# Transposes for the samples' outputs, and another place for half of the state update

### What is the reference?

```python
S = S * gamma + k.T @ v          # state, (128, 256) per sample and head
o = q @ S                        # (256,) per sample and head
mu = mean(o); var = mean((o - mu) ** 2)
o = (o - mu) * rsqrt(var + EPS) * gn_g
```

### What does the change do?

The four fp32 matmuls with four columns of the identity become four transposes with the whole identity, which fill one PSUM bank; the copy picks the 16 columns that it needs out of it. The second half of a head's state update on VectorE comes right behind the first half, at the end of the head, no more behind the first rotation of the next head.

```diff
@@ TensorE, d_step
                 pe.wait_ge(oscen_ready, 2 * g + 2)
                 pe.wait_ge(sp_ready, g + 1)
                 for n in range(4):
-                    mm = pe.matmul(ST[:, 4 * n:4 * n + 4], scm[:, 128 * n:128 * n + 128], ident[:, 0:128:32],
-                                   start=True, stop=True)
+                    mm = pe.transpose(ST[:, 128 * n:128 * n + 128], scm[:, 128 * n:128 * n + 128], ident[:, :])
                 mm.then_inc(step_d, 1)
@@ VectorE, collect
-                src = ST[:, 0:16].rearrange("p (i t j) -> p t i j", i=2, t=2)
+                src = ST[:, :].rearrange("p (i t j r) -> p t i j r", i=2, t=2, j=4)[:, :, :, :, 0]
                 dst = o_t[:, :, TP:NT].rearrange("p t (i j) -> p t i j", i=2)
                 dve.tensor_copy(dst, src).then_inc(o_samples, 1)
@@ VectorE, head
             def head(h, first=False):
                 rotate(h, 0)
-                if not first:
-                    update_state(h - 1, 1)
                 split(h, 5 if first else 2)
                 rotate(h, 1)
@@
                 split(h, 7)
                 update_state(h, 0)
+                update_state(h, 1)
@@ VectorE, after the heads
-            update_state(H - 1, 1)
             for g in range(4):
                 w = WINDOWS[g]
                 split(8, 4 * g + 2)
```

### What does the profiler show before the change?

The page is one execution under the profiler, slowest core; times in us unless marked ns, Lnnn a source line. Parts: engine busy times, 40 slices in busy tenths (PEclk is TensorE's granted clock), DMA queues, the critical chain, the costliest instruction groups (busy, mean ns, idle before and its releaser), DMA issues.

```text
span 967.3 us, 18996 instructions
## 1 busy us (share of the span) xinstructions
PE 926.7 (96%) x7826; PEld 878.1 (91%) x7826; DVE 517.8 (54%) x677; ACT 418.6 (43%) x521; POOL 54.8 (6%) x38
## 2 busy tenths in 40 slices
PE   3777999999999999999999999999999999999997
PEld 1345999999999999999999999999999999999997
DVE  5421566666667656676555334444444444446664
ACT  3211465564655646454434443333343333444330
POOL 0000001011010110102122000000000000000000
PEclk9677999999999999999999999999999999999999
DMA  9999668585684857765554576476476576545535
GB/s 375 415 369 422 238 261 306 166 317 195 222 288 160 308 187 262 248 257 195 188 181 167 189 278 241 164 271 248 172 264 251 182 260 232 205 151 190 182 131 180
DMA packets 40872, 230.23 MB, mean 238 GB/s; under 512 B 8816, under 2 KB 12272, under 8 KB 13936
## 3 DMA queue, kind: packets, MB, share of 16 engines
q1 hardware_dynamic: 40816, 229.39, 65.1%
HBM read 217.16 MB, written 12.22 MB: 237 GB/s over the span
## 4 chain that ended last, share of the span: by engine, by line
PE 87%; DMA 6%; DVE 5%; ACT 1%; issue 1%; SPq 0%; DVEq 0%; ACTq 0%
PE bank L393 26%; PE bank L394 26%; PE bank L395 26%; DMA ada_ring<-ada 5%; PE bank L366 2%; DVE s_t L1071 2%; DVE w_lo L977 2%; PE bank L377 2%; PE bank L582 1%; PE bank L519 1%; DMA sel<-sel_in 1%; PE bank L544 1%; DVE raw L1308 0%; PE bank L385 0%; PE bank L520 0%
## 5 line engine op out<-in xcount | busy, mean ns | idle before, releaser
L393 PE MATMUL bank<-h_hi,w_hi 128*128 128x264 f32 x1504 | 434.3, 289 | 2.5 <-DVE w_lo L977 2.5
L394 PE MATMUL bank<-h_lo,w_hi 128*128 128x264 f32 x1504 | 427.8, 284 | 0.0
L395 PE MATMUL bank<-h_hi,w_lo 128*128 128x264 f32 x1488 | 421.9, 284 | 0.0
L977 DVE TENSOR_TENSOR w_lo<-raw,w_hi 128x2048 fp32r<-128x2048 f32 x133 | 304.3, 2288 | 188.5 <-PE bank L395 186.4
L393 PEld LDWEIGHTS bank<-h_hi,w_hi 128*128 128x128 f32 x1504 | 284.6, 189 | 11.2 <-DVE w_lo L977 5.9
L394 PEld LDWEIGHTS bank<-h_lo,w_hi 128*128 128x128 f32 x1504 | 284.9, 189 | 0.3
L395 PEld LDWEIGHTS bank<-h_hi,w_lo 128*128 128x128 f32 x1488 | 279.6, 188 | 0.0
L679 ACT ACTIVATE w_hi<-raw 128x2048 fp32r<-128x2048 f32 x134 | 256.1, 1912 | 17.2 <-PE bank L395 15.1
L366 PE MATMUL bank<-ada_ring,cpad 128*32 128x256 f32 x512 | 45.3, 498 | 31.5 <-DMA ada_ring<-ada 31.5
L393 PE MATMUL bank<-yb_hi,w_hi 128*128 128x264 f32 x256 | 72.8, 284 | 0.0
L393 PE MATMUL bank<-m_hi,w_hi 128*128 128x264 f32 x256 | 72.6, 284 | 0.0
(11 more groups left out here) (182 smaller groups left out, 889.7 us busy)
## 6 DMA issues: line engine op xcount, KB each, us to landing
raw<-stream SPq DMA_DIRECT2D x136, 1024.0 KB, 4.9
ada_ring<-ada SPq DMA_DIRECT2D x32, 1024.0 KB, 8.9
gate_ring<-ada SPq DMA_DIRECT2D x16, 1024.0 KB, 7.9
s_t<-sret SPq DMA_DIRECT2D x8, 1024.0 KB, 5.2
v_all<-v_dram SPq DMA_DIRECT2D x8, 1024.0 KB, 6.4
nret_s<-s_t SPq DMA_DIRECT2D x8, 1024.0 KB, 8.0
x_t<-xT SPq DMA_DIRECT2D x1, 2112.0 KB, 7.8
raw<-x_tok SPq DMA_DIRECT2D x1, 2048.0 KB, 7.7
```

Source lines behind the costliest of these rows:

```text
L393: pe.matmul(out, wh[:, cols], hi[:, k, :], start=(k == 0), stop=False)
L394: pe.matmul(out, wh[:, cols], lo[:, k, :], start=False, stop=False)
L395: mm = pe.matmul(out, wl[:, cols], hi[:, k, :], start=False, stop=(k == depth - 1))
L977: dve.tensor_tensor(lo, raw[:, c % 3, :], hi.bitcast(f32), ALU.subtract).then_inc(lo_ready, 1)
```

### What were the times without the change?

| | |
|---|---|
| time, median of 3 runs | 964.67 us (963.85 to 967.14) |
| profiled execution, its own time | 969.1 us |
| its span | 967.3 us |
| TensorE matmul busy | 926.7 us, 96% |
| TensorE weight load busy | 878.1 us, 91% |
| VectorE busy | 517.8 us, 54% |
| ScalarE busy | 418.6 us, 43% |
| share of the chain that ended last: TensorE, DMA, VectorE | 87%, 6%, 5% |

### What was expected?

TensorE was taken to bound the kernel where the change acts. Removed waits (2.5 to 3.5 us) plus cheaper turning (2.8 us) sum to 5.3 to 6.3 us: from 964.67 us to 959.0 us, range 956.5 to 962.0.

### Faster or slower?

New time over old: 0.9934, so faster.

The changed kernel takes 959.64 us (median of 6 runs, 957.90 to 961.01) against 965.90 us for the kernel before (6 runs, 963.67 to 969.02). The ratio is 0.9934, 95% interval 0.9910 to 0.9958: 0.66% faster, 6.4 us, with 4.1 to 8.7 us inside the interval. The forecast was a fall of 5.3 to 6.3 us. The profiled execution took 961.01 us, its span 959.1 us.

The account below looks back on a forecast made before the run.

Parts of the forecast that it names:

- What TensorE saves comes off the end: Head loop: TensorE's matmuls follow without a gap, only 2.5 us idle in seven w_lo waits, so its savings shorten the kernel.
- The second half of the state update fits into VectorE's idle stretch, and the low half is then in time: VectorE, heads 1 to 7: 2.40 us move into 4.58 us idle; w_lo ready near 388.7 us, before TensorE asks.
- The gain of that is 0.35 us a head as recorded, up to 0.5 us as the modelled ends hide some: TensorE's wait for w_lo after the sample products, seven heads: removing it saves 2.5 to 3.5 us.
- Four transposes instead of eight passes save 0.35 us a head, 2.8 us over eight: Turning of the samples' outputs on TensorE: 0.95 us falls to 0.60 us, as four transposes on v_t take.
- VectorE's strided copy costs the same: VectorE's copy behind the turning: reads the same 16 values a row at a stride, so no change in cost.
- The rival, TensorE meets the next thing not ready and gives most back: TensorE, 0.9 us earlier each head, waits for next weight unit or buffer; about 964 us; chance within 0.3% 0.13.

### Why was the prediction right, and where a step was off?

The forecast was 959.0 us, within 956.5 to 962.0 us; 959.64 us was measured. As a fall, 5.3 to 6.3 us were forecast, 6.4 us timed (interval 4.1 to 8.7), and 5.8 us lie behind the first sample product in the two traces. The main cause of the outcome is that TensorE bounds the head loop and that each head's period there fell by 0.78 us, 41.115 to 40.333 us, from two separate savings: 0.43 us by VectorE's order (alone: period 40.683 us, ratio 0.9968, interval 0.9954 to 0.9982) and 0.35 us by the transposes (alone: period 40.765 us, ratio 0.9981, interval 0.9966 to 0.9996).

- *What TensorE saves comes off the end: held.* In the trace after, TensorE is busy for all 282.80 us of the seven head periods, though its modelled ends hide a wait of some 0.12 us a head there (below). The converse was run: with each transpose done twice, the period rose again by 0.43 us.
- *The second half of the state update fits into VectorE's idle stretch, and the low half is then in time: held.* The idle time before the head's first rotation fell from 4.58 to 2.28 us, and TensorE's seven waits for w_lo, the low half of a weight unit, 2.5 us together, were gone. The 4.58 us stood in six of the seven heads; in the first it was 3.47 us, and 1.22 us were left there.
- *The gain of that is 0.35 us a head as recorded, up to 0.5 us as the modelled ends hide some: held.* By starts the samples' products and the wait behind them took 1.42 us (1.43 us in six heads) and then 1.00 us, so 0.43 us a head and 3.0 us over seven heads; the recorded idle time of 0.35 us understates a wait behind matmuls with modelled ends.
- *Four transposes instead of eight passes save 0.35 us a head, 2.8 us over eight: the size held, the way to it did not.* It came from busy times, 0.95 less 0.60 us. By starts the slot shrank by 0.45 us, 0.80 to 0.35 us, and about 0.1 us of that came back where the two matmuls of the norm's sum waited longer for osum_lo, the low half of the squares' sum, which GpSimd makes. That the net 0.35 us equals the forecast is luck: two omissions cancel. With GpSimd's squares of the prompt's columns moved ahead of its wait for the samples' outputs, the sum kept its beat and the period fell by a further 0.13 us, of which some 0.03 us had been lost before the change too.
- *VectorE's strided copy costs the same: held.* 0.175 us in both.
- *The rival, TensorE meets the next thing not ready and gives most back: it happened in kind, not in size.* What was not ready was the input of the norm's sum, and it took back 0.09 us of the 0.88 us (0.43 and 0.45) that were saved in each head ahead of it: the sum's stretch, from the product ahead of it to the one behind it, went from 0.40 to 0.49 us.

That a pass of 4 columns costs as much as one of 128 shows in the two runs with eight passes, 0.80 us with 4 columns and 0.79 us with 128, at a granted clock of 1.00. What remains common to the two is a weight load of 128 columns ahead of each pass. The Trainium skill, page "TensorE: Matmul & The Clock Gate", section "LDWEIGHTS (loading the stationary operand)", puts a load's time in ns at its columns over 1.2, which for 128 columns makes an estimate of 107 ns. The passes' spacing in the traces lies near it: 0.10 us between the starts of passes of 4 columns ((0.95 - 0.25) / 7, where 0.25 us is the last pass's own record), 0.11 us of passes of 128 ((1.04 - 0.27) / 7). The loads' own records last longer, 0.19 us ahead of passes of 4 columns and 0.14 us ahead of those of 128, and overlap the passes before them. The weight load as the cause is argued from the spacing; no run changed the load alone.

Why the sum waits longer with the transposes: its chain begins with VectorE's copy, which needs the turning's end, while TensorE's next product starts before that end. Before, the copy began 0.18 us after that product (397.98 and 397.80 us), with the transposes 0.29 us after it (390.13 and 389.84 us). With each transpose done twice, so with no pass saved, it was still 0.28 us (391.66 and 391.38 us), and the sum's stretch took 0.52 us. So it is not the saved passes that put the chain some 0.1 us further behind TensorE, but that VectorE's copy can start only later behind the next product when the turning is done by transposes. Before, the chain was already ending on the beat, and the sum lost only 0.03 us. Why the copy starts later is not shown.

### What carries over to other kernels?

Where one engine runs without gaps, price an edit by the starts of its instructions: the start before the slot to the start behind it; busy times and recorded idle time each missed about 0.1 us a head here, and a busy share of 100% did not rule out a wait. Small fp32 matmuls that only pick or turn data are counted in passes, so a transpose with one pass beats a matmul with two even if it writes 32 times the columns. Look also for work that sits between an engine's wake-up and its next urgent product; if the stretch before it is idle, moving the work costs nothing, and then ask which other chain was ending on the beat.

### What did the runs show of the hardware that was not expected?

In the kernel that squares the prompt's 256 columns early and the 8 samples' columns (16 in two halves) later, GpSimd's squares of these 16 columns took 2.28 us in seven heads and 0.22 us in the eighth. Their view by tile (duration least, median, most in ns):

```profile
L924 POOL TENSOR_TENSOR sq_t<-o_t x8: 216/2279/2280, 149.1 to 430.5; 128x16 f32<-128x16 f32 x8
```

In the seven heads they start just behind a low half of a weight unit (w_lo) on VectorE and end with it; VectorE's timeline in the last of them:

```profile
390.25 2.29 DVE L977 TENSOR_TENSOR w_lo<-raw,w_hi 128x2048 fp32r<-128x2048 f32 x1
```

GpSimd's 2.28 us run from 390.33 to 392.61 us, VectorE's 2.29 us from 390.25 to 392.54 us. In the eighth head VectorE had only instructions of 0.74 us or less there; osum_lo, the low half of the squares' sum, fell beside a w_lo instead and took 2.83 us there and 0.76 us in the other heads. In the changed kernel it is the same with the squares of all 528 columns: 3.13 us beside a w_lo, 1.55 us in the eighth head; they stand in the chain ahead of the norm's sum. VectorE pays too at times: beside the early squares of the prompt, the eight steps of the state update took 5.38 us instead of 4.72 us in six heads. The Trainium skill, page "GPSIMD Engine Reference", section "1. Specifications", says that GpSimd shares its SBUF interfaces with VectorE and contends with VectorE instructions that have two SBUF inputs. This trace agrees: w_lo has two such inputs, raw and w_hi, and 16 columns took ten times as long beside it. No run took w_lo away from beside the squares, so the cause is argued from the times.
